# Transposes ahead of value sums in the pieces of three attention stages

## The diff under test

On TensorE, a piece issues scores, then transposes, then value sums; before, the value sums came second and the transposes third. The waits move with their blocks. The other engines' code is the same. It applies to the class that serves grouped-query and differential attention and to that of window attention.

```diff
--- before.py
+++ after.py
@@ -3760,6 +3760,16 @@
                     mm = pe.matmul(bank(k.ps, 2 + s), self.q_of(2 * g + s, c)[:, i * P:(i + 1) * P],
                                    self.k_of(2 * g + s, c), start=True, stop=True)
                 mm.then_inc(self.scores_done, 1)
+            m = self.done(n - 2)
+            if m is not None:
+                pe.wait_ge(self.norms, self.norm * (m + 1))
+                if m:
+                    pe.wait_ge(self.taken, m)
+                for s in range(2):
+                    for j in range(NT):
+                        mm = pe.transpose(k.ps[:, 4 + s, j * P:(j + 1) * P],
+                                          self.exp[:, maps * m % self.RE, s, j * P:(j + 1) * P], k.const("ident"))
+                mm.then_inc(self.turned, 1)
             m = self.done(n - 3)
             if m is not None:
                 g, i = m // NT, m % NT
@@ -3772,16 +3782,6 @@
                         mm = pe.matmul(self.out(2 * g + s)[:, i * P:(i + 1) * P], self.v_of(2 * g + s, j),
                                        self.pt[:, m % 2, s, j, :], start=(j == 0), stop=(j == NT - 1))
                 mm.then_inc(self.pv_done, 1)
-            m = self.done(n - 2)
-            if m is not None:
-                pe.wait_ge(self.norms, self.norm * (m + 1))
-                if m:
-                    pe.wait_ge(self.taken, m)
-                for s in range(2):
-                    for j in range(NT):
-                        mm = pe.transpose(k.ps[:, 4 + s, j * P:(j + 1) * P],
-                                          self.exp[:, maps * m % self.RE, s, j * P:(j + 1) * P], k.const("ident"))
-                mm.then_inc(self.turned, 1)
             yield
 
     def scalar(self, act):
@@ -4087,6 +4087,17 @@
                     mm = pe.matmul(k.ps[:, 2 + s, 0:w * P], self.qk[half(s), g, b * P:(b + 1) * P],
                                    self.qk[half(s), 4 + g, lo * P:(lo + w) * P], start=True, stop=True)
                 mm.then_inc(self.scores_done, 1)
+            m = n - 2
+            if 0 <= m < self.N:
+                g, b, lo, w = self.place(m)
+                pe.wait_ge(self.norms, 3 * (m + 1))
+                if m:
+                    pe.wait_ge(self.taken, m)
+                for s in range(2):
+                    for j in range(w):
+                        mm = pe.transpose(k.ps[:, 4 + s, j * P:(j + 1) * P],
+                                          self.exp[:, m % self.RE, s, j * P:(j + 1) * P], k.const("ident"))
+                mm.then_inc(self.turned, 1)
             m = n - 3
             if 0 <= m < self.N:
                 g, b, lo, w = self.place(m)
@@ -4099,17 +4110,6 @@
                                        self.v_tok[:, lo + j, 64 * (2 * g + s):64 * (2 * g + s) + 64],
                                        self.pt[:, m % 2, s, j, :], start=(j == 0), stop=(j == w - 1))
                 mm.then_inc(self.pv_done, 1)
-            m = n - 2
-            if 0 <= m < self.N:
-                g, b, lo, w = self.place(m)
-                pe.wait_ge(self.norms, 3 * (m + 1))
-                if m:
-                    pe.wait_ge(self.taken, m)
-                for s in range(2):
-                    for j in range(w):
-                        mm = pe.transpose(k.ps[:, 4 + s, j * P:(j + 1) * P],
-                                          self.exp[:, m % self.RE, s, j * P:(j + 1) * P], k.const("ident"))
-                mm.then_inc(self.turned, 1)
             yield
 
     def scalar(self, act):
```

## The program it belongs to

```python
def gqa_branch(q, k, v, qn_g, kn_g):            # 8 heads of 64, 2 heads of keys and values
    ...
    sc = jnp.einsum('bqgrd,bkgd->bgrqk', qb, k)
    p = jax.nn.softmax(sc, axis=-1)
    return jnp.einsum('bgrqk,bkgd->bqgrd', p, v)

def natten_branch(q, k, v, rpb):                # 8 heads of 64, keys gathered from a window
    ...
    sc = jnp.einsum('bqhd,bqnhd->bhqn', qr, kg) + br[None]
    p = jax.nn.softmax(sc, axis=-1)
    return jnp.einsum('bhqn,bqnhd->bqhd', p, vg)

def diff_branch(q, k, v, lq1, lk1, lq2, lk2, subln_g, lambda_init):   # 4 heads, two maps each
    ...
    sc = jnp.einsum('bqchd,bkchd->bchqk', qb, k) + alibi[None, None]
    p = jax.nn.softmax(sc, axis=-1)
    a = p[:, 0] - lam * p[:, 1]
    return jnp.einsum('bhqk,bkhv->bqhv', a, v)
```

## Baseline

| | |
|---|---|
| median of 3 runs | 3868.08 us (3863.59 to 3870.64) |
| profiled execution | 3865.52 us, span 3863.6 us |
| TensorE products (PE), busy | 3649.7 us, 94% of the span |
| TensorE weight loads (PEld), busy | 2856.7 us, 74% |
| VectorE (DVE), busy | 1968.5 us, 51% |
| ScalarE (ACT), busy | 1628.6 us, 42% |
| granted TensorE clock, mean | 0.97 |

### Profiler output for the unedited kernel

How to read it: one execution, slowest core, us unless ns; L and a number is a source line. 1 busy time by engine, 2 the same in 40 slices (tenths; PEclk the granted TensorE clock), 3 DMA queues, 4 the chain that set the end, 5 groups by cost and what they waited for, 6 DMA issues and landing times. The chain is left out here.

```text
span 3863.6 us, 52128 instructions
## 1 busy us (share of the span) xinstructions
PE 3649.7 (94%) x20468; PEld 2856.7 (74%) x20468; DVE 1968.5 (51%) x3148; ACT 1628.6 (42%) x2528; POOL 401.1 (10%) x353
## 2 busy tenths in 40 slices
PE   7899889969999999899999999999899999999998
PEld 5456677758878887677777788887667777788887
DVE  4879665484443333655545453333555545443332
ACT  4464332545343333356444433223456444433222
POOL 0018234000001111320000001100020000001100
PEclk9899989979999999999999999999999999999999
DMA  3011001203232332112113232233212113232232
GB/s 112 22 41 61 7 2 57 76 1 124 90 100 97 98 95 85 60 50 77 63 50 104 84 101 97 96 97 94 66 48 73 66 47 104 82 105 95 96 94 77
DMA packets 83488, 289.32 MB, mean 75 GB/s; under 512 B 9168, under 2 KB 9296, under 8 KB 82000
## 3 DMA queue, kind: packets, MB, share of 16 engines
q1 hardware_dynamic: 82848, 283.68, 23.1%
q10 hardware_dynamic: 432, 2.78, 0.2%
HBM read 284.32 MB, written 2.10 MB: 74 GB/s over the span
## 5 line engine op out<-in xcount | busy, mean ns | idle before, releaser
L493 DVE TENSOR_TENSOR weights_lo_r<-raw_weights,weights_hi_r 128x1024 fp32r<-128x1024 f32 (+2 forms) x554 | 638.5, 1153 | 1324.5 <-ACT weights_hi_r L487 1324.1
L487 ACT ACTIVATE weights_hi_r<-raw_weights 128x1024 fp32r<-128x1024 f32 (+2 forms) x554 | 546.8, 987 | 1256.5 <-PE ps L566 1201.7
L565 PE MATMUL ps<-xn_r,weights_hi_r 128*128 128x512 f32 x2688 | 1056.4, 393 | 0.0
L564 PE MATMUL ps<-xn_hi,weights_hi_r 128*128 128x512 f32 x1632 | 669.5, 410 | 44.2 <-DVE xn_r L559 12.1
L566 PE MATMUL ps<-xn_hi,weights_lo_r 128*128 128x512 f32 x1632 | 645.9, 396 | 0.0
L565 PEld LDWEIGHTS ps<-xn_r,weights_hi_r 128*128 128x128 f32 x2688 | 511.9, 190 | 106.3 <-issue 5.3
L564 PE MATMUL ps<-y_r,weights_hi_r 128*128 128x512 f32 x1200 | 473.1, 394 | 8.0 <-DVE weights_lo_r L493 5.9
L566 PE MATMUL ps<-y_r,weights_lo_r 128*128 128x512 f32 x1200 | 469.6, 391 | 0.0
L564 PEld LDWEIGHTS ps<-xn_hi,weights_hi_r 128*128 128x128 f32 x1632 | 312.9, 192 | 137.5 <-issue 54.2
L566 PEld LDWEIGHTS ps<-xn_hi,weights_lo_r 128*128 128x128 f32 x1632 | 312.0, 191 | 68.6
L564 PEld LDWEIGHTS ps<-y_r,weights_hi_r 128*128 128x128 f32 x1200 | 227.1, 189 | 61.1 <-issue 12.8
(11 more groups left out here) (566 smaller groups left out, 5255.8 us busy)
## 6 DMA issues: line engine op xcount, KB each, us to landing
raw_weights<-in_w_ffn_dram SPq DMA_DIRECT2D x132, 512.0 KB, 3.7
raw_weights<-in_w_down_dram SPq DMA_DIRECT2D x48, 512.0 KB, 3.6
raw_weights<-in_w_out_dram SPq DMA_DIRECT2D x24, 512.0 KB, 3.5
raw_weights<-in_w_down_dram SPq DMA_DIRECT2D x24, 384.0 KB, 3.1
raw_weights<-in_w_hgrn_dram SPq DMA_DIRECT2D x16, 512.0 KB, 3.5
raw_weights<-in_w_mix_ssm_dram SPq DMA_DIRECT2D x16, 512.0 KB, 3.7
raw_weights<-in_w_a_qk_dram SPq DMA_DIRECT2D x16, 512.0 KB, 3.4
raw_weights<-in_w_mix_a_dram SPq DMA_DIRECT2D x16, 512.0 KB, 3.5
```

Of the source, the lines that this page charges most:

```text
L487: act.activation(self.k.w_hi[:, g % 2, 0:chunk.width], self.k.raw[:, slot, 0:chunk.width], ACT.Copy)\
L493: dve.tensor_tensor(self.k.w_lo[:, g % 2, 0:chunk.width], self.k.raw[:, slot, 0:chunk.width], self.k.w_hi[:, g % 2, 0:chunk.width].bitcast ...
L564: pe.matmul(out, w_hi, x_hi, start=start, stop=False)
L565: pe.matmul(out, w_hi, x_lo, start=False, stop=False)
```

## Forecast, written ahead of the run

The prediction took TensorE to set the pace where the change acts. One added pause of 0.17 us in each of 60 pieces, 10.2 us on 3868.1, gave 3878 us, range 3867 to 3884.

## Measured

The kernel needs nearly the same time, 0.37% more.

The new order takes 3883.61 us (median of 5 runs, 3878.01 to 3884.41) against 3868.08 us before (5 runs, 3860.99 to 3870.64): +15.5 us, ratio 1.0037 with a 95% interval of 1.0026 to 1.0048. The profiled execution took 3883.61 us.

The account below looks back on a forecast made before the run.

Parts of the forecast that it names:

- TensorE sets the pace, so only its order can cost: First layer's attention: TensorE idles 2.7 us in 300 before dense products; ScalarE's copy about 1 us sooner, credited nothing.
- Differential attention is untouched: Differential attention: with two maps, transposes fall in odd pieces and value sums in even ones, so no cost there.
- A pause stands wherever the loaded width changes, and the new order adds one: Grouped-query and window attention, 60 pieces: two width changes after the scores instead of one, the added one 0.17 us.
- The half-width weights may load behind the last transpose without waiting, and the gap only moves: Transposes to value sums: no new gap, time stays at 3868 us; within 0.2% was given 0.34.
- The sum, 60 x 0.17 = 10.2 us: Whole kernel: one added gap of 0.17 us in each of 60 pieces, 10.2 us on 3868.1, so about 3878 us.

## Review

### Why the prediction was right, and what it left out

The new order makes the kernel slower by 15.5 us (3868.1 to 3883.6 us, ratio 1.0037, interval 1.0026 to 1.0048) mainly because TensorE changes the width of its loaded weights (64 or 128 columns) once more in each of 60 attention pieces, and each change costs it 0.17 to 0.18 us: 10.6 us in the traces of the two layers. The forecast was 3878 us, range 3867 to 3884.

- *TensorE sets the pace, so only its order can cost.* This held. Before and after, the dense products of the first layer's attention wait 2.7 us in 300. PE's idle time does not show pauses of 0.17 us, so this alone would not settle it; but the pauses ahead of the scores' weight loads in grouped-query and differential attention of the first layer add up to 11.6 us, 32 in number, before and after. ScalarE did get the transposed probabilities sooner: in grouped-query and differential attention it sat idle 60.7 us ahead of those copies in the whole run, against 80.8 before. No wait of TensorE that the traces show became shorter by it, and the 20 us bought nothing.
- *Differential attention is untouched.* This held. Its transposes and value sums fall in different pieces, so its instructions keep their order. From its first scores to the first grouped-query scores the two layers take 108.4 and 108.2 us before, 108.5 and 108.3 us after.
- *A pause stands wherever the loaded width changes, and the new order adds one.* This held and is shown three ways. The pause behind the scores stays (0.76 us in a grouped-query piece of either order), as the prediction took. The trace after has 30 more pauses of 0.17 us per layer, in front of the dense products. With value sums of all 128 columns, which remove the change of width, the new order costs nothing in the attention: from the first grouped-query scores to the first dense product of the block behind the window stage a layer takes 240.1 us in the old order and 238.9 us in the new. With the transposes between two halves of the value sums, two changes more than before, the same stretch grows by 10.2 us a layer, where the new order adds 5.3. Loading all columns also widens the output from half of PSUM's partitions to all; the two were not separated.
- *The half-width weights may load behind the last transpose without waiting, and the gap only moves.* This way to no slowdown fell: they wait 0.17 us, like the transposes behind value sums before.
- *The sum, 60 x 0.17 = 10.2 us.* The term was sized well: 10.6 us in the traces. The step that fell short is that the sum held nothing else. Measured were 15.5 us (10.1 to 18.6 by the interval), so the time lies 0.4 us inside the upper end of the range, and two of its five runs lie above that end. That the range held is partly luck; that some 10 us are pauses is not. A further 3.2 us of the changed kernel's profile is a short stretch at 1.2 GHz behind the window stage of each layer, where the kernel before keeps 2.4 GHz; it came again in a second profile. Ahead of it TensorE is idle for 1.84 us at a change of blocks, in all kernels alike. It shows in the three profiles with both attention forms in the new order (six stages of six; two of these profiles are of the changed kernel, the third is of the new order with value sums of 128 columns), and in none of the five others (no stage of ten). Why the same pause is followed by it in some kernels and not in others stays open. About 1.7 us of the 15.5 are left, less than the runs of one kernel differ by: one more run of the changed kernel took 3875.1 us, 8.3 above the kernel before, with the same pauses and the same two stretches in its trace.
- *The parts.* With the new order in window attention alone the time was 3870.5 us against 3867.1, and in grouped-query attention alone 3869.3 against 3866.8; the traces grow by 5.4 and 5.2 us over the attention of the two layers, and neither has the lower clock behind the window stages.

The Trainium skill, page "TensorEngine Tiling (Array Packing)", section "Key Properties", has the rule: "Changing tiling mode (not just tile) drains the TensorE". By it the new order drains once more per piece. The trace agrees as far as it goes: it shows a pause of 0.17 us at each change behind products of 128 columns, and it does not show whether TensorE drains in that pause.

### What to carry to other kernels

When small products of different shapes share TensorE, count how often the loaded shape changes in a round, and put products of one shape next to each other and next to the dense work of that shape: here each change less is worth 0.17 to 0.18 us. Read such costs from the pauses between weight loads and from the distance between two marks, since TensorE's busy time counts them as work. Starting work earlier for an engine that nobody waits for bought nothing here, so its price on the engine that sets the pace is all that remains.

### What was not expected of the hardware

The change of width costs the same in each of the directions seen, 0.17 us ahead of the transposes, of the value sums and of the dense product, when 128-column products run before it. The lower clock behind the window stages was not expected either: the same idle time of 1.84 us is followed by full speed in the profiles of five kernels and by a stretch at 1.2 GHz in three profiles of two others, at a cost of about 1.6 us each time. The pauses of 0.17 us are not its cause: the new order with value sums of 128 columns has this stretch without such pauses, and the kernel whose value sums are cut in two has most of them and not the stretch. What is its cause, no run shows.
